# Block choice, softmax finish, key and value loads and gate order moved within the head loop of a hybrid decoder layer

**Profiler page.** One profiled execution on the slowest core, in us unless ns is written; L12 is line 12 of the kernel. 1 busy time (PEld: TensorE's weight loads), 2 busy tenths in 40 slices (PEclk: granted clock), 3 DMA queues, 4 the chain that ended last, 5 costly groups with the idle time before them and its releaser, 6 DMA issues.

```text
span 1714.4 us, 23907 instructions; the slowest of 8 cores (1692.2 to 1714.4 us)
## 1 busy us (share of the span) xinstructions
PE 1665.1 (97%) x8648; PEld 795.8 (46%) x8648; DVE 627.5 (37%) x1186; ACT 395.3 (23%) x684; POOL 115.0 (7%) x221
## 2 busy tenths in 40 slices
PE   6999999999999989999999999999999999999997
PEld 2444555555555444444444444444444444444443
DVE  1772121211112345555455534431131221311586
ACT  2200100001001545565455522401101111011000
POOL 3100000000000000000000010011010010100000
PEclk9999999999999999999999999999999999999999
DMA  9987155444463965577645462446556464441831
GB/s 137 175 167 139 58 99 99 89 90 89 89 118 66 212 99 134 126 152 161 147 106 119 98 110 44 80 69 110 92 90 115 80 123 80 72 83 37 260 145 74
DMA packets 80721, 190.07 MB, mean 111 GB/s; under 512 B 12704, under 2 KB 42016, under 8 KB 74720
## 3 DMA queue, kind: packets, MB, share of 16 engines
q0 software_dynamic: 31248, 110.18, 39.3%
q1 hardware_dynamic: 49360, 78.36, 15.5%
HBM read 273.09 MB, written 25.59 MB: 174 GB/s over the span
## 4 chain that ended last, share of the span: by engine, by line
PE 90%; DMA 6%; DVE 2%; issue 1%; POOL 0%; DVEq 0%; ACT 0%; SPq 0%; ACTq 0%; POOLq 0%
PE ps L564 34%; PE ps L604 10%; PE ps L762 10%; PE ps L619 10%; PE ps L772 6%; PE ps L659 3%; PE ps L644 3%; PE ps L548 3%; PE ps L540 3%; DMA R_P<-sel_scr 2%; PE ps L612 2%; PE ps L530 2%; PE ps L522 2%; DMA R_P<-rec_scr 1%; PE ps L680 1%; DMA rec_scr<-rq 1%
## 5 line engine op out<-in xcount | busy, mean ns | idle before, releaser
L564 PE MATMUL ps<-R_XT,R_P 128*128 128x512 bf16 x3072 | 707.2, 381 | 3.0 <-DVE R_P L1108 3.0
L564 PEld LDWEIGHTS ps<-R_XT,R_P 128*128 128x128 bf16 x3072 | 298.9, 98 | 347.5 <-issue 9.3
L879 ACT ACTIVATE R_P<-ps 128x512 bf16<-128x512 f32 (+2 forms) x320 | 163.1, 556 | 58.9 <-PE ps L644 53.7
L762 PE MATMUL ps<-R_Y,R_P 128*128 128x512 bf16 x768 | 168.4, 379 | 0.0
L619 PE MATMUL ps<-R_MG,R_P 128*128 128x512 bf16 x768 | 168.1, 379 | 0.0
L604 PE MATMUL ps<-R_P,R_Y 128*128 128x384 bf16 x1024 | 167.7, 326 | 0.0
L914 ACT ACTIVATE R_P<-ps 128x512 f32<-128x512 f32 x96 | 57.3, 597 | 418.4 <-PE ps L564 418.4
L1145 DVE TENSOR_TENSOR R_P<-R_P 128x512 bf16<-128x512 bf16 (+2 forms) x336 | 117.4, 371 | 62.1 <-ACT R_P L879 44.5
L1244 DVE TENSOR_TENSOR rden<-ps,R_P 128x512 f32<-128x512 f32 x32 | 22.1, 692 | 320.4 <-PE ps L762 320.1
L604 PEld LDWEIGHTS ps<-R_P,R_Y 128*128 128x128 bf16 x1024 | 100.2, 98 | 67.1
L659 PE MATMUL ps<-R_P,R_MG 128*128 128x512 bf16 (+3 forms) x432 | 116.4, 313 | 11.6 <-DVE R_P L1145 8.1
(11 more groups left out here) (122 smaller groups left out, 1092.2 us busy)
## 6 DMA issues: line engine op xcount, KB each, us to landing
R_P<-wA POOLq DMA_DIRECT2D x96, 512.0 KB, 6.1
R_P<-xc POOLq DMA_DIRECT2D x8, 1536.0 KB, 14.4
R_P<-wbr POOLq DMA_DIRECT2D x48, 256.0 KB, 4.9
R_MG<-kT_scr SPq DMA_DIRECT2D x8, 1024.0 KB, 14.3
R_MG<-v_scr SPq DMA_DIRECT2D x8, 1024.0 KB, 16.3
kT_scr<-R_P SPq DMA_DIRECT2D x8, 768.0 KB, 3.8
v_scr<-R_P SPq DMA_DIRECT2D x16, 384.0 KB, 3.1
R_Y<-wA POOLq DMA_DIRECT2D x8, 512.0 KB, 17.7
```

What stands on the lines that cost most here:

```text
L564: i = h.matmul(PS[bank_of[name]][:, :], lhsT=ws[sl][:, kc, :], rhs=xT[:, kc, half * 512:(half + 1) * 512], start=kc == 0, stop=kc == 15)
L762: i = h.matmul(PS[b][:, :], lhsT=wbr_sb[fc % 2][br][:, kc, :], rhs=Y[:, br * 8 + kc, half * 512:(half + 1) * 512], start=kc == 0, stop=kc ...
L879: h.activation(out=pT[k % 8][:, 0:w], in_=PS[banks.of("s", hd, ui)][:, 0:w], func=AF.Exp, scale=SCALE_A).then_inc(act_exp.handle, act_exp. ...
```

**Old kernel.**

- time of the profiled execution: 1715.98 us
- span of its slowest core, core 3: 1714.4 us
- spans of the eight cores, 0 to 7: 1692.2, 1711.1, 1696.6, 1714.4, 1712.5, 1693.0, 1709.1, 1692.2 us
- granted clock of core 3; of core 7: 0.991; 0.995
- busy on core 3: PE / DVE / ACT: 1665.1 / 627.5 / 395.3 us
- idle ahead of PE, first stage (weights of vg, L522): 13.5 us
- load of one head's keys, 1024 KB, issue to landing (median): 14.3 us
- load of one head's values, 1024 KB: 16.3 us

**Computes.**

```python
proj = x @ w_in                       # 8192 rows of 2048; split into q k v z | u v z_g | ...
# A: blocks of 256 keys; each query sees its own block and its 3 best past blocks
s_blk = q . mean(k_block)             # past blocks only
_, sel = lax.top_k(s_blk, 3)
p     = softmax(q . k_sel * scale, with the own block, causal)
y_a   = (p @ v) * silu(z_a)
# B: per group, one masked 128x128 matrix over chunks of 128 positions
y_g   = gelu(u) * (w_causal @ vc + b_s) * silu(z_g)
```

**Change tried.** The next head's block scores are computed at unit 27 of the current head instead of behind its last unit, in the bank of the side projections; DVE makes the choice in three pieces, behind units 30, 33 and 36. DVE's `finish` of the second half moves from the end of the head to unit 10 of the next head (for the last head it stays). Keys and values of the next head are loaded after the first half's sums are turned, instead of two heads ahead at the end of a head. The first three mask tiles are loaded ahead of the second half's reciprocals, the other five behind them. On PE the order behind the units is zg, transposed choice, u (first half), mix, u (second half), z instead of zg, z, u, mix, and ACT and the weight stream follow it.

```diff
@@ -270,7 +270,7 @@
             W += [("q", 0, wA[0])] * (c == 7) + [("mk", c, wmk[c]), ("mv", c, wmv[c])]
         W += [("z", 0, wA[24]), ("zg", 0, wA[48]), ("u", 0, wA[32])]
         for h in range(1, 8):
-            W += [("q", h, wA[h]), ("zg", h, wA[48 + h]), ("z", h, wA[24 + h]), ("u", h, wA[32 + h])]
+            W += [("q", h, wA[h]), ("zg", h, wA[48 + h]), ("u", h, wA[32 + h]), ("z", h, wA[24 + h])]
         for c in range(4):
             W += [("qc", 2 * c + i, wA[56 + 2 * c + i]) for i in range(2)] + [("zc", 2 * c + i, wA[64 + 2 * c + i]) for i in range(2)]
         for fc in range(16):
@@ -334,7 +334,7 @@
                     stream(("mk", g - 1), ("mv", g - 1))
             stream(("q", 0), ("mk", 7), ("mv", 7), ("z", 0), ("zg", 0), ("u", 0))
             for hd in range(1, 8):
-                stream(("q", hd), ("zg", hd), ("z", hd), ("u", hd))
+                stream(("q", hd), ("zg", hd), ("u", hd), ("z", hd))
 
             def load_wbr(fc):
                 for br in range(3):
@@ -438,8 +438,6 @@
             load_vh(0)
             for g in range(3, 8):
                 load_mask(0, g)
-            load_kt(1)
-            load_vh(1)
 
             def turn_sums(hd, half):
 
@@ -459,19 +457,23 @@
                     l_rec[half].handle, l_rec[half].up(hd, by=16))
 
             for hd in range(8):
+                nxt = hd + 1
                 turn_sums(hd, 0)
+                if nxt < 8:
+                    if hd >= 1:
+                        e.wait_ge(pe_att, "pv", hd - 1, NU // 4 - 1)
+                    load_kt(nxt)
+                    load_vh(nxt)
                 hand_round(hd, 0)
                 turn_sums(hd, 1)
-                if hd + 1 < 8:
-                    store_sel(h, e, hd + 1)
+                if nxt < 8:
+                    store_sel(h, e, nxt)
+                    for g in range(3):
+                        load_mask(nxt, g)
                 hand_round(hd, 1)
-                if hd + 1 < 8:
-                    for g in range(8):
-                        load_mask(hd + 1, g)
-                e.wait_ge(pe_att, "pv", hd, NU // 4 - 1)
-                if hd + 2 < 8:
-                    load_kt(hd + 2)
-                    load_vh(hd + 2)
+                if nxt < 8:
+                    for g in range(3, 8):
+                        load_mask(nxt, g)
 
             e.wait_ge(pe_proj, "g2", 15, 1)
             for tt in range(6):
@@ -691,21 +693,21 @@
                         proj((3,), *early, 0, range(4 * ui, 4 * ui + 4))
                     elif 6 <= ui < 22:
                         proj((3,), *early, 1, range(ui - 6, ui - 5))
+                    elif ui == 27 and nxt < 8:
+                        block_scores((3,), nxt)
                     if ui >= LAG:
                         pv(hd, ui - LAG)
                 for n in range(LAG):
                     proj(SCORES, *late, 0, range(4 * n, 4 * n + 4))
                     pv(hd, NU - LAG + n)
-                if nxt < 8:
-                    block_scores(SCORES, nxt)
                 proj(SCORES, *late, 1)
                 if nxt < 8:
+                    transpose_sel(SCORES, nxt)
+                    proj(SCORES, "u", nxt, 0)
+                    mix(SCORES, nxt)
+                    proj(SCORES, "u", nxt, 1)
                     proj(SCORES, "z", nxt, 0)
-                    transpose_sel(SCORES, nxt)
                     proj(SCORES, "z", nxt, 1)
-                    proj(SCORES, "u", nxt, 0)
-                    proj(SCORES, "u", nxt, 1)
-                    mix(SCORES, nxt)
 
 
             def score_c(hc, half, mt):
@@ -886,10 +888,10 @@
                     break
                 e.wait_ge(dve_mix, hd, 1, "y")
                 gated("zg", nxt, szg, AF.Silu)
+                gated("u", nxt, gu, AF.Gelu_apprx_tanh)
                 if hd >= 1:
                     e.wait_ge(dve_fin, hd - 1, 1, "y")
                 gated("z", nxt, sz[nxt % 2], AF.Silu)
-                gated("u", nxt, gu, AF.Gelu_apprx_tanh)
 
             def zc_in(c):
                 hc = c // 2
@@ -1022,6 +1024,11 @@
 
             def select(hd):
 
+                past_scores(hd)
+                three_best(hd)
+                seen_blocks(hd)
+
+            def past_scores(hd):
                 up = lambda what: dve_sel.up(hd, what)
                 e.wait_ge(pe_att, "sb", hd)
                 if hd >= 1:
@@ -1033,11 +1040,17 @@
                 e.wait_ge(dve_sel, hd, "sm")
                 e.wait_ge(dve_c, "pm1")
                 h.tensor_tensor(out=sm, in0=sm, in1=pm1[:], op=ALU.add).then_inc(dve_sel.handle, up("sm1"))
+
+            def three_best(hd):
+                up = lambda what: dve_sel.up(hd, what)
                 e.wait_ge(dve_sel, hd, "sm1")
                 for tt in range(8):
                     h.max(out=top8[:, tt, :], in_=sm[:, tt, :]).then_inc(dve_sel.handle, up(("top", tt)))
                 e.wait_ge(dve_sel, hd, ("top", 7))
                 h.tensor_tensor(out=sel, in0=sm, in1=top8[:, :, 2:3].broadcast_to([128, 8, 16]), op=ALU.is_ge).then_inc(dve_sel.handle, up("ge"))
+
+            def seen_blocks(hd):
+                up = lambda what: dve_sel.up(hd, what)
                 e.wait_ge(dve_sel, hd, "ge")
                 h.tensor_tensor(out=sel, in0=sel, in1=past_s[:], op=ALU.mult).then_inc(dve_sel.handle, up("sel"))
                 e.wait_ge(dve_sel, hd, "sel")
@@ -1190,19 +1203,28 @@
                         q_in(nxt)
                     if ui == 22 and nxt == 8:
                         qc_in(0)
-                    if ui == NU - 6:
+                    if ui == 10 and hd >= 1:
+                        finish(hd - 1, 1)
+                    if ui == 34:
                         invert_sums(hd, 0)
+                    if nxt < 8:
+                        if ui == 30:
+                            past_scores(nxt)
+                        elif ui == 33:
+                            three_best(nxt)
+                        elif ui == 36:
+                            seen_blocks(nxt)
                 take_sums(hd, 1)
                 if nxt < 8:
-                    select(nxt)
                     turned_sel(nxt)
                 else:
                     qc_in(1)
+                finish(hd, 0)
                 invert_sums(hd, 1)
-                finish(hd, 0)
-                finish(hd, 1)
                 if nxt < 8:
                     mixed(nxt)
+                else:
+                    finish(hd, 1)
 
             def finish_c(hc, half):
                 hs = slice(half * 512, (half + 1) * 512)
```

**After the run.** The edit saved 1.2% of the run time.

The changed kernel takes 1697.15 us against 1718.11 us before, each the median of four executions: ratio 0.9875, 95% interval 0.9856 to 0.9894, some 21 us. Some executions of either kernel are slow, with the cores of a die at a lower granted clock (one of the four after: 2006.76 us, clocks 0.82 to 0.84); every ratio here and every time in the table of experiments leaves them out, and without that one the median after is 1696.55 us. The profiled execution took 1695.69 us, with a span of 1694.1 us on its slowest core.

A forecast was written before the change was run, and what follows sets the result against it. The prediction took PE to set the pace in the head loop, with only its waits and clock able to give time; 11 + 4 + 5 - 3.5 = 16.5 us gave about 1701 us, 8 times in 10 between 1691 and 1715 us.

The forecast's parts named there:

- all three waits: PE's waits at the start of a head, slowest core: 9.0 us mix eviction, 8.1 us masked probabilities, 3.3 us diagonal ones.
- one DVE queue: At a head's end on DVE: second half's finish waited 11.40 us for reciprocals, mix eviction behind it; claimed to cause the waits.
- 11 us from the finish: PE at the start of a head: the 9.0 us and 3.3 us waits go almost wholly, say 11 us.
- 4 us from the masks: PE at the start of a head: half of the 8.1 us wait for masked probabilities goes, 4 us.
- The 3.3 us for the diagonal mask: PE's wait for diagonal probabilities at the start of a head, slowest core, expected to go almost wholly.
- the 8.1 us: PE's wait for masked probabilities on the slowest core, placed at the start of a head; half expected to go.
- 11 + 4 + 5 - 3.5: Head loop: 11 us mix and diagonal waits, 4 us mask waits, 5 us clock, less 3.5 us for the choice; 16.5 us.
- The cost of the choice in the last third: The choice falls between masks while PE follows four units behind: 0.5 us in each of seven heads, 3.5 us lost.
- The clock: Core 3's 0.97 over 400 us of the head loop, worth up to 12 us; a third to half back, 5 us.
- The strongest way to the other side: Mid-head, 2 MB of keys and values delay sums' round trips; PE stalls 3 us more per head, near 1727 us; slower: 0.12.
- The bound: Faster cores bound the gain: core 7 ended at 1692.2 us, only about 9 us of PE idle in the same stretch.

**Why the prediction was right, and where its reasons were not.**

**The time.** I forecast 1701 us within 1691 to 1715; it measured 1697.15 us, 21 us below the kernel before where 16.5 us were forecast. That it came out this near is in part luck: the split among the causes and the worth of the clock were both off, as told below.

**Main cause of the measured outcome.** Around each head's end PE waited for two things that lay behind one another: the eviction of the mix bank (`mixed`), which stood on DVE behind a finish waiting for reciprocals from DRAM, and the next head's block masks, which SyncE sent too late. The slowest core, core 3, had 20.4 us of such waits and a clock of 0.97 over 400 us. The change removes both at once, and leaves 2.8 us of small waits and a clock of 1.00; this core's head loop went from 417.8 to 394.3 us. Neither part does it alone. The finish moved alone gained 5 us (ratio 0.9971), for the waits for block masks grew from 5.0 to 13.5 us on one core. With everything changed but the finish the kernel took 1778.3 us, some 58 us more than the kernel before, and with the old order on PE as well 1758.1 us, some 43 us more: reciprocals then travel behind three masks with `mixed` behind them, and DVE waited 14.3 to 22.8 us for them at each head's end on one core.

**The step that I got wrong** is the cause that I gave for all three waits, "one DVE queue", with 11 us from the finish and only 4 us from the masks, though I had seen that these were issued behind the reciprocals. By taking the waits of one profile as separate terms I missed that a wait ended by A can hide one for B. The kernel before shows it on core 3: its long waits for the mix bank (2.88 us at 791.6, 2.72 us at 844.9) and for missing masks (3.85 us at 641.9, 2.81 us at 744.3) are in different heads. The 3.3 us for the diagonal mask don't belong to the finish at all: they were 4.2 us with the finish moved alone and 4.5 us with only the order on PE put back, so it is the order that removes them. And not every wait was at the start of a head: 1.47 us of the 8.1 us (at 709.4) came near a head's end, where DVE had waited 1.70 us for the first half's sums ahead of the masks. On core 3 all 20.4 us went, 2.8 us came, and 5.9 us came back beyond the waits: 23.5 us where 11 + 4 + 5 - 3.5 was the forecast.

What gets the masks in on time is a chain on SyncE: when the choice is stored, what slips in front of that store, and where the masks stand. This is worked out from SyncE's issues at 56 head ends, medians in us from the store of the second half's sums:

| kernel | first mask sent | mask 3 sent, or with all eight |
|---|---|---|
| before | 10.6 | 10.6 |
| before + finish moved | 10.7 | 10.7 |
| before + finish moved + first masks early | 9.6 | 20.8 |
| after | 4.9 | 15.3 |
| after, masks behind the reciprocals | 10.2 | 10.2 |
| after, choice put back | 9.5 | 21.3 |
| after, loads put back | 4.7 | 15.0 |
| after, order put back | 4.9 | 16.6 |

In one head of the changed kernel DVE uses the first mask some 20 us and mask 3 (from unit 11 of the 40 on) some 27.5 us after the sums' store. 15.3 us leave room; 21.3 us, with 6 to 9 us to land (medians for this mask on three cores) and up to 26.5 us in single heads, don't. With the choice put back alone the kernel took 1704.7 us (ratio 0.9902), with all masks behind the reciprocals 1704.7 us (0.9909), with the loads put back 1711.1 us (0.9948), with the order put back 1701.2 us (0.9922), against 1696.6 us (0.9875). These losses overlap and can't be summed, and for the first two the intervals of the ratios overlap with the changed kernel's; their traces show the longer waits of PE (12.9 and 11.8 us on one core each). When the masks are sent isn't all. With the choice put back DVE also waited 9.9 us on one core for the reciprocals of the moved finish at unit 10. And with the loads put back the masks go out as in the changed kernel, so that loss has another cause: DVE waits at unit 34 for sums that travel behind 2 MB (2.30 us in one head), with the masks and PE behind it.

**The cost of the choice in the last third.** I charged 3.5 us; on core 3 it is 1.9 us, in nine waits of at most 0.3 us. With the choice left at the end PE waits 2.5 us, seven times up to 0.4 us, for the transposed choice. So on this core the move costs no more than what it replaces.

**The clock.** I expected a third to a half of 12 us back, 5 us; core 3's loop gained 5.9 us beyond its waits. The mechanism held, the number by luck: not a part of the clock came back but all of it (0.97 to 1.00 in the same 400 us), and it was worth half of the 0.03 x 400 us that I had put on it. Why half isn't shown. With the finish put back alone the same stretch had 0.92, with 67.4 us of waits for `mixed`.

**The strongest way to the other side** was that 2 MB of keys and values in mid-head would hold up the small transfers on SyncE's queue. They would if they stood ahead, and it was the old place where they did: with the loads put back, the first half's sums took 6.7 us to DRAM in the median and 12.8 at most, and in the kernel before 2.9 and 13.7 us. In the changed kernel the loads are issued behind that trip, which takes 1.7 us. I read "same queue" and did not look at who is ahead of whom.

**The bound.** I took the cores that ended early as a bound for the gain, and that held: they gained little (core 7's loop went from 397.9 to 394.3 us), and all eight now end at 1686 to 1694 us.

**What stays open.** Why four cores ended some 20 us later than the other four before the change isn't settled. What the record shows is that it was always one core of each pair of neighbours, with PE waits for the mix bank of 8.8 to 10.3 us on the four late cores of the profiled execution and 1.1 to 1.5 us on the four early ones. That suggests that the two cores of a pair disturb one another's transfers, and a change that sends them at other times may have ended that; no run tests it. The kernel with the loads put back spread more than the others, so its 12 to 15 us are less sure than the direction. No run moved the weight stream by itself, and none put the finish back with the masks behind the reciprocals.

**What to carry to other kernels.**

When a profile lists two waits in the same place, ask what the second would be if the first were gone before adding up: here fixing the larger one alone gave 5 us, fixing both chains 21 us. When a wait names an instruction of an in-order engine, look at what that engine itself waited for just before: PE's "wait for a mask" was at times a wait for sums or reciprocals. An in-order engine that must wait for a transfer should do so where the data has long landed, and the more so when the transfer is moved back to make room for others. On one queue of transfers put the tiny round trips ahead of the megabytes, and read from the issue times of every engine what stands in front of each.

**What the runs showed of the hardware that was not expected.**

- A 32 KB store took 1.5 us with a weight tile (512 KB in the chip's memory, float32 in DRAM and so twice that) issued 0.08 us behind it and 6.4 us with one issued 0.43 us ahead, on another engine's queue; medians 1.8 and 5.7 us over 56 head ends.
- A 2 KB store behind three masks (1.3 MB) took 8.2 us in the median and 14.2 at most; in the kernel before, without them, 2.55 us in the median.
- Issuing the eight mask transfers (2.3 MB) kept SyncE busy for 11.98 us at one head's end, 7.7 us in the median and 15.8 at most over 56 head ends of the kernel before.
- Of two neighbouring cores that run the same program one ended early and one late in every one of 31 executions of the kernel before, 18.1 us apart in the median; after the change all eight end within 8 us.
- ScalarE loads its table once more per head (silu, gelu, silu instead of silu, gelu), 1.28 us each, and no wait listed for PE names ScalarE; the Trainium skill, "ScalarE: Activation LUTs", section "What ACT_TABLE_LOAD costs", gives 1283 ns for it, and the trace agrees.
